# Attention probabilities normalised on VectorE before their transposes, beside convolution steps of 528 columns

### What does this kernel compute?

```python
s_win = jnp.where(valid, s_win - alibi, NEG_INF)
sink_col = jnp.broadcast_to(sink_f[None, :, :, None, None, None], s_win.shape[:-1] + (1,))
p = jax.nn.softmax(jnp.concatenate([s_meta, s_win, sink_col], axis=-1), axis=-1)
p_meta = p[..., :N_META].astype(v.dtype)
p_win = p[..., N_META:N_META + 3 * BLOCK].astype(v.dtype)
o_real = (jnp.einsum('bhgnqm,bmhd->bnqhgd', p_meta, vm)
          + jnp.einsum('bhgnqk,bnkhd->bnqhgd', p_win, vwin))
...
hc = lax.conv_general_dilated(hc, dw_w, window_strides=(1,), padding=[(CONV_PAD, CONV_PAD)],
                              dimension_numbers=('NWC', 'WIO', 'NWC'),
                              feature_group_count=CONV_W) + dw_b
```

### What does the change do?

The products that spread the reciprocal, their PSUM space, ScalarE's copy of them and the buffer `wide` go. VectorE multiplies the probabilities of a unit (two instructions of 128x400, in place, with the reciprocal as a scalar for each partition) after the row maximum of the unit two later, and TensorE's transposes wait for that. The store becomes a plain copy out of PSUM. Transposes, value products and the store come one step later (lags 3, 4 and 6 in place of 2, 3 and 5), and the reciprocal comes first in VectorE's step.

```diff
@@ tensor engine
                 def turn(u, b, i, bp):
-                    pe.wait_ge(exp_done, u + 1)
+                    pe.wait_ge(probs_ready, u + 1)
...
-                    pe.wait_ge(inverse_ready, u + 1)
-                    to = o_ps[:, i // 2, i % 2, :, :]
-                    for g in range(N_KV):
-                        nc.tensor.matmul(to[half[g], 1, :], inverse[:, i, g:g + 1].to_broadcast([P, HEAD]), k.ident[:, :],
-                                         start=True, stop=True)
+                    to = o_ps[:, i // 2, i % 2, 0:P]
...
-                units(pe, [(0, score), (3, value), (2, turn)])
+                units(pe, [(0, score), (4, value), (3, turn)])
@@ scalar engine
-                def spread_inverse(u, b, i, bp):
...
-                units(act, [(1, exps), (4, spread_inverse), (2, copies)])
+                units(act, [(1, exps), (3, copies)])
@@ vector engine
                     dve.wait_ge(total_ready, u + 1)
-                    wait(dve, o_ready, u - 3)
+                    wait(dve, probs_ready, u - 3)
                     nc.vector.reciprocal(inverse[:, i, :], total[:, i, :]).then_inc(inverse_ready, 1)
+
+                def norm(u, b, i, bp):
+                    dve.wait_ge(inverse_ready, u + 1)
+                    for g in range(N_KV):
+                        ins = nc.vector.tensor_scalar(probs[:, i, g, :], probs[:, i, g, :], inverse[:, i, g:g + 1], None,
+                                                      ALU.mult)
+                    ins.then_inc(probs_ready, 1)
...
-                    dve.wait_ge(spread, b * 2 + (i // 2 + 1))
-                    nc.vector.tensor_tensor(k.qT[:, i - 1:i + 1, ds(b * P, P)], o_ps[:, i // 2, :, 0, :],
-                                            wide[i // 2][:, :, :], ALU.mult).then_inc(o_stored, 1)
+                    dve.wait_ge(o_ready, u + 1)
+                    nc.vector.tensor_copy(k.qT[:, i - 1:i + 1, ds(b * P, P)], o_ps[:, i // 2, :, 0:P]).then_inc(o_stored, 1)
...
-                units(dve, [(0, soft), (2, invert), (0, convolve), (5, store)])
+                units(dve, [(2, invert), (0, soft), (2, norm), (0, convolve), (6, store)])
```

More of the change, by code:

```diff
@@ L638, in attend @@
         pT = two("pT", [P, 4, N_KV, P])
-        wide = two("wide", [P, 2, P])
         q_block = two("q_block", [P, GROUP, P])
@@ L644, in attend @@
         pt_ps = ctx.enter_context(nc.psum_tensor("attend_pt_ps", [P, 2, 2, N_KV, P], F32))
-        o_ps = ctx.enter_context(nc.psum_tensor("attend_o_ps", [P, 2, 2, 2, P], F32))
+        o_ps = ctx.enter_context(nc.psum_tensor("attend_o_ps", [P, 2, 2, 2 * P], F32))
         empty_made = sem("empty_made")
@@ L665, in attend @@
         o_ready = sem("o_ready")
-        spread = sem("spread")
+        probs_ready = sem("probs_ready")
         o_stored = sem("o_stored")
@@ L816, in value @@
                                 v_j, p_j = k.v_meta[:, half[g]], pT[i % 2][0:META, j, g, :]
-                            mm = nc.tensor.matmul(to[half[g], 0, :], v_j, p_j, start=j == 0, stop=j == 3)
+                            mm = nc.tensor.matmul(to[half[g], :], v_j, p_j, start=j == 0, stop=j == 3)
                     mm.then_inc(o_ready, 1)
```

### Where does the old version spend its time?

One profiled execution on the slowest core, in us unless ns is written; L12 is line 12 of the kernel. 1 busy time (PEld: TensorE's weight loads), 2 busy tenths in 40 slices (PEclk: granted clock), 3 DMA queues, 4 the chain that ended last, 5 costly groups with the idle time before them and its releaser, 6 DMA issues.

```text
span 3615.8 us, 61501 instructions
## 1 busy us (share of the span) xinstructions
PE 3456.6 (96%) x22082; PEld 3045.9 (84%) x22082; DVE 2279.0 (63%) x3011; ACT 1544.4 (43%) x2161; POOL 828.0 (23%) x772
## 2 busy tenths in 40 slices
PE   7999989949985999999999999999999999999998
PEld 5777766627865999999999999999999999999997
DVE  2299987755654555555555566666666676676675
ACT  2222246653432333334444444444445445454554
POOL 0000032331221222222222222321221222222322
PEclk8999999979987999999999999999999999999999
DMA  3000000022224555555556656666667777667666
GB/s 113 24 18 24 1 25 0 0 53 97 102 90 133 153 163 175 174 171 172 173 176 177 179 174 186 194 213 213 205 216 218 217 225 222 217 219 231 217 214 198
DMA packets 385224, 539.62 MB, mean 149 GB/s; under 512 B 22242, under 2 KB 288483, under 8 KB 385092
## 3 DMA queue, kind: packets, MB, share of 16 engines
q1 hardware_dynamic: 356372, 454.56, 38.2%
q0 software_dynamic: 25712, 82.50, 10.0%
q10 hardware_dynamic: 3040, 1.14, 0.1%
HBM read 478.74 MB, written 59.38 MB: 149 GB/s over the span
## 4 chain that ended last, share of the span: by engine, by line
PE 68%; DMA 0%; DVE 0%; issue 0%; ACTq 0%; ACT 0%; POOLq 0%
PE experts_gu_ps L1885 14%; PE experts_gu_ps L1886 14%; PE experts_gu_ps L1884 14%; PE experts_dn_ps L1900 8%; PE experts_dn_ps L1898 8%; PE experts_dn_ps L1899 8%; PE experts_xt_ps L1863 2%; DMA experts_xs<-hn_rows,experts_index 0%; DMA experts_index<-slot_list 0%; DVE experts_wl L1932 0%; ACTq L1687 0%; DVE experts_xl L1940 0%; ACT experts_xh L1805 0%; POOLq L1600 0%; POOLq L1730 0%
## 5 line engine op out<-in xcount | busy, mean ns | idle before, releaser
L1884 PE MATMUL experts_gu_ps<-experts_xh,experts_wh 128*128 128x256 f32 (+12 forms) x4096 | 1185.2, 289 | 2.9 <-DVE experts_xl L1940 1.6
L1885 PE MATMUL experts_gu_ps<-experts_xl,experts_wh 128*128 128x256 f32 (+12 forms) x4096 | 1185.8, 289 | 0.0
L1886 PE MATMUL experts_gu_ps<-experts_xh,experts_wl 128*128 128x256 f32 (+12 forms) x4096 | 1185.0, 289 | 0.0
L1932 DVE TENSOR_TENSOR experts_wl<-experts_raw,experts_wh 128x2048 fp32r<-128x2048 f32 x388 | 1012.0, 2615 | 196.2 <-ACT experts_wh L1799 196.2
L1884 PEld LDWEIGHTS experts_gu_ps<-experts_xh,experts_wh 128*128 128x128 f32 x4096 | 779.3, 190 | 4.9 <-issue 3.7
L1885 PEld LDWEIGHTS experts_gu_ps<-experts_xl,experts_wh 128*128 128x128 f32 x4096 | 779.7, 190 | 1.2
L1886 PEld LDWEIGHTS experts_gu_ps<-experts_xh,experts_wl 128*128 128x128 f32 x4096 | 779.2, 190 | 0.2 <-issue 0.2
L1799 ACT ACTIVATE experts_wh<-experts_raw 128x2048 fp32r<-128x2048 f32 x388 | 740.3, 1908 | 12.2 <-DMA experts_raw<-in_w_gate_up 11.3
L1966 DVE TENSOR_SCALAR experts_g_act<-experts_gu_ps,bias_gu 128x256 f32<-128x256 f32 (+1 forms) x256 | 137.8, 538 | 630.7 <-PE experts_gu_ps L1886 630.7
L1898 PE MATMUL experts_dn_ps<-experts_wh,experts_ah 128*128 128x512 f32 x1232 | 491.4, 399 | 0.0
L1828 ACT ACTIVATE experts_sg<-experts_g_act 128x256 f32<-128x256 f32 (+1 forms) x256 | 118.3, 462 | 857.1 <-DVE experts_g_act L1966 857.1
(11 more groups left out here) (235 smaller groups left out, 3677.5 us busy)
## 6 DMA issues: line engine op xcount, KB each, us to landing
experts_raw<-in_w_gate_up SPq DMA_DIRECT2D x520, 512.0 KB, 4.6
experts_raw<-in_w_down SPq DMA_DIRECT2D x256, 512.0 KB, 4.7
project_x_rows<-in_x SPq DMA_DIRECT2D x16, 512.0 KB, 3.4
route_x_t<-in_x SPq DMA_DIRECT2D x16, 512.0 KB, 4.0
hn_rows<-route_hn SPq DMA_DIRECT2D x16, 512.0 KB, 2.8
out<-route_h2b SPq DMA_DIRECT2D x16, 512.0 KB, 2.7
project_w_in<-in_w_in SPq DMA_DIRECT2D x8, 896.0 KB, 12.0
conv_norm_w_raw<-in_w_out SPq DMA_DIRECT2D x2, 1024.0 KB, 10.2
```

The costliest lines, as they stand in the source:

```text
L1884: nc.tensor.matmul(o, h[:, kk, at], xh[:, kk, 0:width], start=kk == 0, stop=False)
L1885: nc.tensor.matmul(o, h[:, kk, at], xl[:, kk, 0:width], start=False, stop=False)
L1886: mm = nc.tensor.matmul(o, lo[:, kk, at], xh[:, kk, 0:width], start=False, stop=kk == KD - 1)
L1932: nc.vector.tensor_tensor(wl[c % 3][:, ks, :], raw[(2 * c + part) % 3][:, :, :], wh[c % 3][:, ks, :].bitcast(F32), ALU.subtract) \
```

### How long did it take before?

| | before |
|---|---|
| time, median of 3 | 3624.44 us (3619.5 to 3626.33) |
| profiled execution: time, span | 3617.39 us, 3615.8 us |
| whole span, busy: PE, DVE, ACT, POOL | 96%, 63%, 43%, 23% |
| 530 to 580 us, busy: PE, DVE, ACT, POOL | 50.00, 39.76, 32.30, 14.31 us of 50 |
| 660 to 700 us, busy: PE, DVE, ACT, POOL | 40.00, 32.13, 25.69, 12.09 us of 40 |
| 720 to 740 us, busy: PE, DVE, ACT, POOL | 17.27, 4.35, 8.67, 1.08 us of 20 |
| granted TensorE clock, 530 to 720 us | 1.00 |

### Faster or slower?

Run time stayed within half a per cent, up by 0.17%.

| | before | after |
|---|---|---|
| median of 20 executions each, us | 3621.74 (3616.12 to 3627.65) | 3627.22 (3624.69 to 3632.43) |
| ratio, 95% interval | | 1.0017 [1.001, 1.0024] |
| span of the profiled execution, us | 3615.8 | 3623.1 |
| first score product to the norm's first product, us | 481.53 to 736.54: 255.01 | 479.21 to 744.70: 265.49 |
| from there to the end, us | 2879.3 | 2878.4 |

The pace of a unit is the time between the tenth and the 58th row maximum divided by 48: (706.56 - 515.62) / 48 after, (700.82 - 516.26) / 48 before. The kernel is slower by 0.17%, and the attention stage is longer by 10.5 us in this pair of profiles: 48 x 0.133 = 6.4 us in the steady part, 2.6 us from the last row maximum to the norm's first product (12.0 us before, 14.6 us after), and 1.5 us in the rest, most of it ahead of the tenth unit.

What follows compares the result with a forecast made beforehand. The prediction took TensorE to bound attention before the change and VectorE after it, at about 4.2 us a unit. It summed 3624 + 20 (VectorE's excess) - 1 (last units) + 2 (longer pipeline) + 2 (GpSimd) = 3647 us, range 3633 to 3661 us.

Steps and rivals of the forecast that it cites:

- TensorE bounds attention before the change, and the spreading products hold it for 0.27 us a unit: Attention: TensorE runs without a gap at 3.84 us a unit; without the spreading products it alone could go at 3.57 us.
- The two multiplications cost VectorE 0.88 us a unit: VectorE in attention: two added 128x400 multiplications at an estimated 0.44 us each, from 0.505 ns a column and 236 ns fixed.
- Of the 0.88 us the slack of 0.55 us is used up, and VectorE becomes the bound at about 4.2 us a unit: VectorE's wait for scores absorbs 0.55 us; 0.33 us is left over in each of 60 units with convolution steps, 20 us.
- GpSimd's copies stretch VectorE's work, 2 us: Attention: VectorE's work may stretch where GpSimd copies at the same time, convolution steps already averaging 848 ns; 2 us added.
- The scores can run ahead of VectorE, since they wait only for exponentials two units back: TensorE's score products in attention: claimed still able to run ahead of VectorE after the change; no size given.
- The last four units win 0.3 us each, and the longer pipeline costs one to three us at the end: End of attention: last four units, without convolution steps, may win (-1 in the sum); transposes' extra hand-over costs time (+2).
- The way to the other side: multiplications overlapping back to back, both engines below 3.75 us, 3616 us: Rival in attention: multiplications cost 0.27 us each, pace some 3.75 us, about 3616 us; faster by over 0.2% had chance 0.05.

### Why was the prediction wrong?

The measured outcome is 3627.22 us against 3621.74 us, slower by 5.5 us; 3647 us, slower by 23 us, was predicted.

**The main cause.** The change lengthens a loop between two engines that runs through the banks for the attention outputs. Every second value product on TensorE waits for the store that is last in VectorE's step; that step starts with a row maximum, which waits for scores that TensorE makes after the value product before. Where GpSimd copies q and k, VectorE's part of the loop grew from 3.27 to 4.26 us (to 3.90 us where it copies v): the two multiplications add 0.68 us, and 0.59 us comes from the new lag of the store, which puts it one step later, into those steps in which GpSimd's copies stretch the convolution additions ahead of it (2.04 us in place of 1.45 us a pair beside the copies of q and k; 1.69 us beside the copy of v). The earlier reciprocal gives 0.28 us back. One unit takes 3.978 us in place of 3.845 us. With the store one step earlier and nothing else changed the kernel took 3611.42 us and 3.728 us a unit; with the store ahead of the convolution additions 3609.6 us and 3.628 us a unit. Both did all the work of the changed kernel. In both no value product waited for a store, while in the changed kernel they waited 16.0 us in 25 places. Leaving out the multiplications in the half of the steps that have the store brought the pace to 3.740 us, and leaving them out in the other half left it at 3.978 us. That the loop sets the pace is shown by these runs; how its growth divides between the multiplications and the stretched additions is read from the two traces. By an estimate from the steady loops of the changed kernel, 8.13 and 7.79 us, pairs of additions of 1.44 us in place of 2.04 and 1.69 us would leave 7.53 and 7.54 us, or 3.77 us a unit, less than before the change: by this estimate the multiplications alone would not have made attention slower. No run changed only that.

**TensorE bounds attention before the change, and the spreading products hold it for 0.27 us a unit.** Right, and the saving is a little smaller. TensorE is without a gap before, at 3.845 us a unit; without spreading products and with the store ahead of the additions, so that no product waits for it, TensorE is again without a gap, at 3.628 us, which is 0.22 us less.

**The two multiplications cost VectorE 0.88 us a unit.** Too much by 0.20 us. They took 0.422 us each, where 0.44 us was estimated, but the second starts 0.34 us after the first and the convolution 0.68 us after the first. Durations of single instructions overlap when they follow each other: in a stretch of 138.05 us in the middle of the changed kernel's attention the durations and the idle times of VectorE's groups add up to 150.5 us. The Trainium skill has such a cost in "Vector Engine (DVE) Microarchitecture Reference", section "Measured stream behaviour on trn2": about 75 ns of fixed cost for each instruction once the queue overlaps them. The trace has more here: at the 0.505 ns a column between the larger multiplications (753 ns at 1024 columns, 1141 ns at 1792) 400 columns take 0.20 us, and the step from one to the next is 0.34 us, so 0.14 us remain.

**Of the 0.88 us the slack of 0.55 us is used up, and VectorE becomes the bound at about 4.2 us a unit.** This is the step that failed, in the size and in the kind. The slack was about right, but VectorE's load grew by less than the slack. With the store one step earlier VectorE did all its work in 3.73 us a unit and did not wait for scores in the steady part; before the change its work took 3.845 - 0.55 = 3.29 us. So the change costs VectorE about 0.44 us a unit and not 0.88 us: the multiplications take 0.68 us, and most of the rest comes back because the reciprocal no longer stands between the row maximum and the additions (0.28 us in one step of each trace: from the start of the maximum it was 1.49 us to the additions, and is 1.21 us to the multiplications). VectorE was not the bound in the changed kernel either, where it still waited 0.26 us a unit for scores. The pace came from the loop through the output banks, which the prediction does not have.

**GpSimd's copies stretch VectorE's work, 2 us.** Right for the mean and wrong for the place. The additions went from 848 to 866 ns, which is 0.036 us a unit and 2 us over 60 units. But the mean hides that pairs beside copies are longer than the others, and the store moved behind the long ones.

**The scores can run ahead of VectorE, since they wait only for exponentials two units back.** Wrong, and the reason why the kernel could become slower at all. The scores have that one semaphore ahead of them, but they also stand behind the value products and transposes in TensorE's own order, and the value products wait for the store. The semaphore list of the instruction was read, the engine's order was not. The Trainium skill says in "Perfetto Trace Analysis", section "Optimization Strategy", that the same gap coming back on the engine that should be saturated can mean that there is not enough SBUF or PSUM for the next tile. The trace agrees as far as the place goes: TensorE's gap of up to 0.8 us comes back every two units, at the bank in PSUM that the next output needs. It was cured by emptying the bank earlier; more banks were not tried.

**The last four units win 0.3 us each, and the longer pipeline costs one to three us at the end.** The first is smaller: from the 60th row maximum to the last it took 15.52 us after and 16.07 us before, 0.14 us a unit. The second is right: 2.6 us from the last row maximum to the norm's first product, in all profiles with the change (14.6 against 12.0 us).

**The way to the other side: multiplications overlapping back to back, both engines below 3.75 us, 3616 us.** The overlap is real, but it leaves 0.34 us for each multiplication and not the 0.27 us of the condition, and 3.75 us does not follow from that condition: a cost equal to the slack leaves VectorE at 3.84 us. The kernel did end below 3616 us once the store no longer closed the loop, at 3611.42 us with the store one step earlier and at 3609.6 us with it ahead of the additions, where the gain from the reciprocal's place is part of it. In the changed kernel as it is, this way could not show.

**What stays open.** In the profiles attention is 10.5 us longer with the change, and the medians differ by 5.5 us. With the store ahead of the additions attention is 8.2 us shorter than before, and the median, against the kernel before as timed beside it, 10.6 us lower; with the store one step earlier it is 4.8 and 8.8 us. Among the kernels with the change both measures agree: against the changed kernel attention is shorter by 18.7 and 15.3 us in these two, and the median lower by 17.6 and 15.8 us. So 2 to 5 us between them and the kernel before lie elsewhere. The start of attention, after a projection stage that no kernel changes, lies between 479.2 and 486.3 us in the seven profiles; with one profile of each kernel this can't be settled.

### What carries over to other kernels?

Idle time of an engine is not free to fill only because it is long enough. Before work is put on it, follow the wait around: which buffer does the waiting engine need, what empties it, where does that stand in its engine's step, and what does that step wait for. If the way comes back to the start, add up its parts and compare them with the engines' own pace for the same number of units; filler work that nothing waits for belongs behind the instruction that frees a buffer, and a lag that is one step longer than it has to be can close the loop, which here cost 0.25 us a unit. When a lag changes, look also at what the other engines do beside the step in which the instruction now stands. And take the cost of an added instruction from start to start, not from its duration.

### What did the runs show of the hardware?

The convolution additions (two SBUF inputs, 528 columns) depend on what GpSimd does beside them: a pair took 1.44 us without and 2.04 us with GpSimd's copies of q and k. The Trainium skill has this in "SBUF — State Buffer", section "Who interferes with whom": a VectorE instruction with two SBUF inputs contends with a GpSimd instruction that reads SBUF. The trace agrees in the direction. The mere order of VectorE's step moves this: with the store, which reads PSUM, between the multiplications and the additions, the mean of one addition fell from 866 to 796 ns, 0.14 us a unit, and the pace from VectorE's 3.73 us to TensorE's 3.63 us. The rows fit a simple reading, that the store covers part of GpSimd's copies. In the changed kernel the additions start 0.26 us after the copy of q (708.19 and 708.45) and take 2.04 us; with the store between them they start 0.59 us after it (650.02 and 650.61) and take 1.71 us. In the kernel before, the store stands in the steps without copies, and there the same reordering left the additions at 845 ns (848 ns before it). No run moved the copies alone, so this reading is not shown by a run of its own.

A VectorE instruction that follows another starts before the other's duration is over: two multiplications of 128x400, 0.422 us each, started 0.34 us apart, and the instruction behind them 0.68 us after the first.
